# A two-block model on one core: the place of a head's softmax sum and division in VectorE's order

### Which function is being tuned?

```python
def dilated_attention_mixture(q, k, v):
    outs, lses = [], []
    for window, dilation in DILATED_GROUPS:        # (128, 1), (512, 4), (2048, 16)
        o, l = dilated_window_attention(q, k, v, window, dilation)
        outs.append(o)
        lses.append(l)
    weights = jax.nn.softmax(jnp.stack(lses, axis=0), axis=0)
    return jnp.sum(weights[..., None] * jnp.stack(outs, axis=0), axis=0)

def token_mixer(h, w_in, conv_w, conv_b, gate_bias, mlstm_norm_gain, w_out):
    proj = h @ w_in
    ...
    attn_out = merge_heads(dilated_attention_mixture(aq, ak, av))
    ...
    h_fwd = mlstm_direction(mq, mk, mv, gates[0], gates[1])
    h_bwd = flip(mlstm_direction(flip(mq), flip(mk), flip(mv), flip(gates[2]), flip(gates[3])))
    ...
    merged = jnp.concatenate([attn_out, mlstm_out], axis=-1).astype(h.dtype)
    return merged @ w_out
```

### Which lines change?

In steps 6 to 12 of each mixer, `attn_weights(n - 5)` stands ahead of `advance(u + n + 4)`, which makes the next split, where it stood behind it. These are 7 heads in each of 2 mixers. No instruction is added, removed or altered, and the call for head 0, in step 5, stays where it is.

```diff
                     if n in (8, 10):
                         low_of_heads((n - 8) // 2)
+                    if 6 <= n < 13:
+                        attn_weights(n - 5)
                     if n < 13:
                         advance(u + n + 4)
                     if n == 1:
...
                         for d in range(2):
                             mask_exponents(d)
-                    if 6 <= n < 13:
-                        attn_weights(n - 5)
                     if n in MIX_CONV_UNITS[:-1]:
                         q_or_k_conv(MIX_CONV_UNITS.index(n))
```

### What does the profiler show before the change?

How to read it: one execution, slowest core, us unless ns; L and a number is a source line. 1 busy time by engine, 2 the same in 40 slices (tenths; PEclk the granted TensorE clock), 3 DMA queues, 4 the chain that set the end, 5 groups by cost and what they waited for, 6 DMA issues and landing times.

```text
span 2110.3 us, 26807 instructions
## 1 busy us (share of the span) xinstructions
PE 2080.4 (99%) x10338; PEld 1734.7 (82%) x10338; DVE 1680.3 (80%) x2862; ACT 1015.1 (48%) x1172; POOL 108.3 (5%) x239
## 2 busy tenths in 40 slices
PE   7999999999999999999999999999999999999998
PEld 6988877888978889888888888778888888878887
DVE  5788889886579776798888876879888877788976
ACT  4454445444564444454454444654445444565442
POOL 0010010000010000000010000010000000001000
PEclk9999999999999999999999999999999999999999
DMA  8576555756455556565567555346556755435652
GB/s 273 163 238 228 195 165 199 212 195 199 141 178 193 188 181 200 178 219 188 191 204 228 192 178 176 114 152 204 186 176 220 232 188 192 158 102 173 196 190 90
DMA packets 291182, 394.42 MB, mean 187 GB/s; under 512 B 9956, under 2 KB 257044, under 8 KB 290928
## 3 DMA queue, kind: packets, MB, share of 16 engines
q1 hardware_dynamic: 284032, 368.22, 53.4%
q10 hardware_dynamic: 4032, 14.68, 2.0%
q0 software_dynamic: 2992, 9.81, 1.7%
HBM read 391.60 MB, written 2.12 MB: 187 GB/s over the span
## 4 chain that ended last, share of the span: by engine, by line
PE 91%; DVE 6%; ACT 1%; issue 1%; POOL 0%; DMA 0%; SPq 0%; POOLq 0%; DVEq 0%; ACTq 0%
PE psum L553 27%; PE psum L554 27%; PE psum L555 27%; PE psum L583 2%; PE psum L580 2%; PE psum L587 2%; DVE w_lo L1513 1%; PE psum L676 1%; ACT squares L1177 1%; PE psum L1028 0%; DVE X L1989 0%; PE psum L1056 0%; DVE Y L1540 0%; DMA raw<-in_conv_w_in 0%; PE psum L721 0%
## 5 line engine op out<-in xcount | busy, mean ns | idle before, releaser
L1513 DVE TENSOR_TENSOR w_lo<-raw,w_hi 128x2048 fp32r<-128x2048 f32 x349 | 795.2, 2289 | 143.2 <-ACT w_hi L1151 139.9
L1151 ACT ACTIVATE w_hi<-raw 128x2048 fp32r<-128x2048 f32 x349 | 663.6, 1909 | 124.6 <-PE psum L555 90.1
L553 PE MATMUL psum<-w_hi,xT 128*128 128x512 f32 (+1 forms) x1424 | 554.3, 389 | 1.0 <-DVE xT L1693 1.0
L554 PE MATMUL psum<-w_lo,xT 128*128 128x512 f32 (+1 forms) x1424 | 551.2, 387 | 0.0
L555 PE MATMUL psum<-w_hi,xT 128*128 128x512 f32 (+1 forms) x1424 | 550.4, 387 | 0.0
L1564 DVE STREAM_TRANSPOSE h_turned<-h_full 32x128 f32<-32x128 f32 x1408 | 425.9, 303 | 21.0
L553 PEld LDWEIGHTS psum<-w_hi,xT 128*128 128x128 f32 x1424 | 267.3, 188 | 62.0 <-issue 4.2
L555 PEld LDWEIGHTS psum<-w_hi,xT 128*128 128x128 f32 x1424 | 267.7, 188 | 55.9
L554 PEld LDWEIGHTS psum<-w_lo,xT 128*128 128x128 f32 x1424 | 267.7, 188 | 54.8
L553 PE MATMUL psum<-w_hi,h_hi 128*128 128x512 f32 x768 | 302.9, 394 | 0.0
L554 PE MATMUL psum<-w_lo,h_hi 128*128 128x512 f32 x768 | 301.5, 393 | 0.0
(11 more groups left out here) (228 smaller groups left out, 1688.9 us busy)
## 6 DMA issues: line engine op xcount, KB each, us to landing
raw<-in_ffn_w_in SPq DMA_DIRECT2D x176, 512.0 KB, 4.8
raw<-in_ffn_w_gate SPq DMA_DIRECT2D x88, 512.0 KB, 4.0
raw<-in_ffn_w_up SPq DMA_DIRECT2D x88, 512.0 KB, 5.0
raw<-in_ffn_w_down SPq DMA_DIRECT2D x44, 1024.0 KB, 4.9
raw<-in_ffn_w_out SPq DMA_DIRECT2D x44, 1024.0 KB, 4.9
raw<-in_conv_w_in SPq DMA_DIRECT2D x20, 1024.0 KB, 5.3
raw<-in_mix_w_in SPq DMA_DIRECT2D x16, 1024.0 KB, 5.3
raw<-in_mix_w_in SPq DMA_DIRECT2D x24, 512.0 KB, 4.7
```

What stands on the lines that cost most here:

```text
L553: pe.matmul(dst, l_hi, r_hi, start=first, stop=False, skip_group_check=loose)
L554: pe.matmul(dst, l_hi, r_lo, start=False, stop=False, skip_group_check=loose)
L1151: return act.activation(dst, source, ACT.Copy, **kw)
L1513: dve.tensor_tensor(w_lo[u % LO_RING][:], raw[u % LO_RING][:], f32(w_hi[hi_slot[u]][:]), ALU.subtract).then_inc(lo_ready, 1)
```

### How long did it take before?

| | before |
|---|---|
| time, median of 3 runs | 2111.06 us |
| the profiled execution: its time / its span | 2112.16 us / 2110.3 us |
| TensorE (PE) busy | 2080.4 us, 99% |
| VectorE (DVE) busy | 1680.3 us, 80% |
| ScalarE (ACT) busy | 1015.1 us, 48% |
| chain of work that ended last | PE 91%, DVE 6%, ACT 1% |
| first mixer, 1296 to 1386 us (90 us): PE / DVE / ACT busy | 87.02 / 75.19 / 56.07 us |

### What was expected?

TensorE was taken to set the end almost everywhere, with VectorE level in the mixers. Waits of 4.4 us less 0.26 us idle, plus 0.6 us, made 4.7 us per mixer, 9.4 us for both: 2120.5 us, range 2115 to 2128 us.

### Did it help?

Run time went up by 0.74%.

The changed kernel took 2127.41 us (median of four runs, 2124.26 to 2129.96), where the kernel before took 2111.05 us. The ratio is 1.0074 with a 95% interval from 1.0062 to 1.0086, so it is slower by 0.74%, or 16.4 us. The profiled execution took 2129.89 us at a span of 2128.0 us, 17.7 us above the span before.

The account below looks back on a forecast made before the run.

Parts of the forecast that it names:

- VectorE is level with TensorE up to step 10: In the mixers up to step 10, VectorE has only 0.26 us idle, so TensorE waits for whatever its list gains.
- Five waits of 4.4 us in each mixer: VectorE waits for the exponential: about 1.0 us in steps 6, 7 and 9, 0.7 us in steps 8 and 10.
- 0.6 us for steps 11 and 12: Allowance per mixer: VectorE's idle time absorbs its wait there, but the next mLSTM head stands behind split and wait.
- 4.7 us for one mixer: 4.1 us left of the five waits after the idle 0.26 us, plus 0.6 us for steps 11 and 12.
- The splits come later but in time: In the mixers, the splits come later, but still three units ahead of their use.
- The way to the other side: Waits overlap with unseen slack; only the heads' earlier weights count, removing TensorE's 0.5 us in each mixer: 2110 us.
- The sum of 9.4 us: Cost of both mixers at 4.7 us each, giving about 2120.5 us.
- The upper end of the range: 2128 us: ScalarE still at its weight copy when the maxima come, making each wait up to 1 us longer.

### Why was the prediction right, and what it left out?

The main cause of the 16.4 us is that VectorE, which had nothing to spare in the mixers up to step 10, now stands for each exponential. With half of the split put between row maxima and sum in six of the seven steps, so that the wait is filled, and the weights put back behind the split in the seventh, the kernel took 2110.69 us against 2110.98 us of before in that comparison. The waits cost 5.4 us for each mixer at full clock (83.5 against 78.1 us), 10.8 us in all. There TensorE's waits grew by 5.0 us, and none of them is for a low part of the weights, which the split makes. The other 5.6 us are put down to TensorE's clock. In the profiled execution, one of the slower ones, it fell to half behind waits in one mixer, which cost 4.87 us, and for a few microseconds behind the other, where 1.6 us were lost.

- *VectorE is level with TensorE up to step 10, so its waits reach the end.* Right. With the change in steps 6 to 8 alone, waits of 2.6 us made the mixer whose clock held 2.50 us longer.
- *Five waits of 4.4 us in each mixer, about 1.0 us each and 0.7 us where a small subtraction covers some.* Right: 0.97, 0.98, 0.64, 1.21 and 0.64 us, together 4.44 us, in the mixer at full clock. The trace before gave this size directly, as the 0.91 us of the exponential behind the maxima.
- *0.6 us for steps 11 and 12.* Somewhat small: the change in these steps alone cost 0.86 us for each mixer, of which 0.4 us show as TensorE's waits for the mLSTM head that now stands behind wait and split.
- *4.7 us for one mixer.* Measured 5.4 us. Steps 11 and 12 are 0.26 us of the difference; the remaining 0.4 us lie in the steps up to 10 and were not taken apart.
- *The splits come later but in time.* Right: TensorE waited for no low part in the mixers, not even with a whole convolution moved ahead of the sum in steps 6 to 8, which made a low part 5.1 us late. With the half split in the gap one that was 1.6 us late cost nothing.
- *The way to the other side: only the earlier weights of the heads count.* Not so. TensorE's waits for these weights, 0.6 us in a mixer before, are gone, but the wait for the divided mLSTM head, which was to disappear, grew from 0.5 to 3.9 us in the mixer at full clock.
- *The sum of 9.4 us, hence 2120.5 us.* This step was 7.0 us too small: 1.4 us are the two mixers at full clock, and 5.6 us are the clock of TensorE, for which it had no term. A wait was counted at its own length. But in mixer one the granted clock was 0.50 for 10 us behind a 2.7 us wait, and for a shorter time behind one of 1.8 us, and that mixer took 4.87 us more than the one whose clock held. With matmuls that nobody reads put into two of TensorE's waits, the clock held in both mixers, each took 83.5 us, and the four runs lay from 2123.55 to 2124.85 us instead of 2124.26 to 2129.96 us.
- *The upper end of the range.* The median lies inside the range, but near its upper end and not for the reason that was given, and two of the four runs (2129.89 and 2129.96 us) lie above 2128 us. That it lies inside is thus partly luck. The end was set by ScalarE still being busy when the maxima come. That showed in one place, step 9, where ScalarE loads a table for 1.28 us ahead of the exponential and VectorE stood 1.21 us, or 2.12 us in the mixer where TensorE had just run at half clock.

The Trainium skill ("ScalarE: Activation LUTs", What ACT_TABLE_LOAD costs) gives about 1283 ns for such a load, and about 2.66 us for a whole switch with its drain. This trace agrees with the first, 1.28 us, and not with the second: from the end of ScalarE's weight copy at 1341.14 us to the start of the exponential at 1342.45 us it shows 1.31 us.

### What carries over to other kernels?

When two pieces of work on one engine stand around a trip to another engine and back, whatever lies between them hides the trip. Before moving the second piece forward, look at how long the other engine needs and keep that much independent work in the gap; half of a 2.3 us split was enough here for a 1 us trip, and a 3.6 us piece was too much, since it made the weights late and TensorE stood 1.6 us for them. And where new waits reach TensorE, add a term for its clock: the waits here cost 10.8 us, and the falls of the clock in and behind the mixers about half as much again.

### What did the runs show of the hardware?

TensorE's granted clock fell to half behind waits of only 1.8 and 2.7 us, on an engine that was busy 98% of the span, and it did not do so each time: with waits of VectorE that are alike within 0.9 us, the first profile of the changed kernel has the long fall in mixer one and the second has one in mixer two. Its eight runs spread from 2124.26 to 2129.96 us, and their mean granted clock goes with the time: 0.994 in the two at 2129.9 us, 0.995 and 0.996 in the three from 2127.3 to 2128.8 us, 0.997 and 0.998 in the three from 2124.3 to 2124.9 us. The Trainium skill ("TensorE: Matmul & The Clock Gate", What's actually happening) describes a gate with a half and a full rate, set by TensorE's recent activity; the granted clocks of 0.50 and 1.00 agree with the two levels. Behind a mixer there can be a shorter fall that the kernel before shows as well: its granted clock was 0.57 from 1380 to 1384 us after the last wait of mixer one and 1.00 behind mixer two, and its own runs spread from 2110.66 to 2113.00 us. From the end of mixer one to the start of mixer two it took 439.0 us with this fall, and the kernel with half a split in the gap, whose clock held there, took 437.5 us. What decides in a given execution was not tried.
